# A hybrid decoder step on eight cores: order of the two branches, of the first value tiles, of the gate exponentials and of the last tile

## The edit

In all five engine programs the test of the core's parity is inverted, so that the even role is the body of the `If` and the odd role that of the `Else`. In role a, V starts at the fourth row tile instead of the sixth, the first exponentials stand among the G groups, and those of head 1 among the steps that heads() does later. In role b the parts of the prefix are placed one unit earlier, the M groups take another order, with the last transpose among them, the order of V's tiles is another, and two weight blocks wait for row loads. In both roles the last stage takes the 64-row tile second to last. The same inversion in the other four engines' blocks is left out below.

```diff
@@ -312,31 +313,33 @@
         logit(0)
         logit(1)
         self.add("decay", 0)
-        aux = {U - 3: [("own1", 0)], U - 1: [("own1", 1)]}
+        aux = collections.defaultdict(list)
         for p in range(1, len(nt)):
             x, y, z = range(first[p], first[p] + 3)
-            for k, items in enumerate([[("pre1", x), ("pre1", y), ("pre2", x, 0)], [("pre2", x, 1)],
+            for k, items in enumerate([[("pre1", x)], [("pre1", y), ("pre2", x, 0)], [("pre2", x, 1)],
                                        [("pre1", z), ("pre2", y, 0)], [("pre2", y, 1)],
                                        [("pre2", z, 0)], [("pre2", z, 1)]]):
-                aux[8 * (p - 1) + k] = items
+                aux[8 * (p - 1) + k - 1] = items
+        aux[U - 3].append(("own1", 0))
+        aux[U - 1].append(("own1", 1))
+        for item in aux[-1]:
+            self.do(item)
         for u, (hf, h, dk) in enumerate(self.units):
-            turn = u % 8 == 7 and u + 1 < U
-            if turn:
+            if u % 8 == 6 and u + 2 < U:
                 self.add("alr_pre", hf + 1, banks=(self.dbank(),))
             if u + 2 < U and u % 8 < 6:
                 logit(u + 2)
-            if turn:
+            self.add("KP", u, banks=(self.dbank(),), blk=h)
+            if u % 8 == 7 and u + 1 < U:
                 logit(u + 1)
                 logit(u + 2)
-            self.add("KP", u, banks=(self.dbank(),), blk=h)
             if u + 1 < U:
                 self.add("decay", u + 1)
             if u > 0:
                 self.add("kd_tr", u - 1, banks=(self.bank(4),))
             self.add("KPe", u)
-            for item in aux.get(u, []):
+            for item in aux[u]:
                 self.do(item)
-        self.add("kd_tr", U - 1, banks=(self.bank(4),))
         self.blk = 3
 
     def own_and_m(self):
@@ -356,8 +359,15 @@
         for _ in range(2):
             for it in ms.pop(0):
                 self.do(it)
-        for m in range(32):
-            self.add("M", m, banks=(self.dbank(),))
+        first, second = [2 * dc for dc in range(16)], [2 * dc + 1 for dc in range(16)]
+        self.m_order = first[:2]
+        for x in range(14):
+            self.m_order += [second[x], first[x + 2]]
+        self.m_order += second[14:]
+        for m, k in enumerate(self.m_order):
+            self.add("M", k, banks=(self.dbank(),))
+            if m == 0:
+                self.add("kd_tr", len(self.units) - 1, banks=(self.bank(4),))
             for _ in range(2 if len(ms) > 32 - m else 1):
                 if ms:
                     for it in ms.pop(0):
@@ -382,14 +392,14 @@
         self.add("own1", 1)
         for i in range(nt):
             self.do(("own2", i, 0))
-            if i >= 5:
-                v(order.pop(0))
             self.do(("own2", i, 1))
             if i + 2 < nt:
                 self.add("own1", i + 2)
-            if i == 1:
+            if i == 0:
                 self.add("rm")
                 self.add("w_split")
+            if i >= 3:
+                v(order.pop(0))
             for x in range(3):
                 if third[x] == i:
                     self.do(("alr_own", x))
@@ -402,13 +412,17 @@
         self.do(("lg", 0, 1, 2))
         for ti in small:
             v(ti)
-        for item in [("g1", 0, 0), ("g1", 0, 1), ("g2", 0, 0), ("g2", 0, 1), ("p3",)]:
-            self.do(item)
+        self.do(("g1", 0, 0))
+        self.do(("g1", 0, 1))
+        self.add("p3")
         for g2 in range(2):
             b = self.next_blk()
             for j in range(2):
                 for i in range(3):
                     self.add("G", 0, 2 * g2 + j, i, banks=(self.dbank(),), blk=b)
+                    if (g2, j, i) == (0, 1, 0):
+                        self.do(("g2", 0, 0))
+                        self.do(("g2", 0, 1))
         b = self.next_blk()
         for dk in range(2):
             for i in range(3):
@@ -420,15 +434,16 @@
             for dk in range(2):
                 self.add("Q", 0, i, dk, banks=(self.dbank(),), blk=b)
                 self.do(lg.pop(0))
-        for it in gates:
-            if it[0] != "lg":
+        self.do(("g1", 1, 0))
+        self.do(("g1", 1, 1))
+        prep = self.prep(0)
+        self.pend = [prep[:2], prep[2:3], [("g2", 1, 0)], [("g2", 1, 1)]] + [[it] for it in prep[3:-2]] + [prep[-2:]]
+
+    def catch_up(self):
+
+        if self.pend:
+            for it in self.pend.pop(0):
                 self.do(it)
-        self.pend = self.prep(0)
-
-    def catch_up(self):
-
-        if self.pend:
-            self.do(self.pend.pop(0))
             if not self.pend:
                 self.smp_ready = 1
                 self.add("smp_first")
@@ -477,7 +492,8 @@
                 todo = mix
             b = self.next_blk()
             k = 0
-            groups = [("V", h, t) for t in range(1, R.NCH)] + [("V", h, 0), ("V", h, R.NCH)]
+            part = list(range(1 + R.NFULL, R.NCH))
+            groups = [("V", h, t) for t in [1, 2, 3] + part + [4, 5, 6, 0] + list(range(7, 1 + R.NFULL)) + [R.NCH]]
             if R.NPRE:
                 groups += [("MV", h, 0), ("MV", h, 1)]
             for item in groups:
@@ -626,19 +642,20 @@
             for ti in range(R.NO):
                 self.add("D", p, ti, 0, banks=(held[ti] if ti < 4 else self.nbank(8),), blk=b)
             rest = [self.next_blk() for _ in range(3)]
-            for ti in range(R.NO):
+            self.last = list(range(R.NO - 2)) + [R.NO - 1, R.NO - 2]
+            for x, ti in enumerate(self.last):
+                before = self.last[x - 1]
                 for g in range(1, 4):
                     self.add("D", p, ti, g, banks=(self.nbank(8),), blk=rest[g - 1])
-                    if g == 1 and ti >= 1:
-                        self.add("fin_a", ti - 1)
-                if ti >= 1:
-                    self.add("fin_b", ti - 1, 0)
-                    if ti < R.NO - 1:
-                        self.add("fin_b", ti - 1, 1)
-            self.add("fin_a", R.NO - 1)
-            self.add("fin_b", R.NO - 2, 1)
-            self.add("fin_b", R.NO - 1, 0)
-            self.add("fin_b", R.NO - 1, 1)
+                    if g == 1 and x:
+                        self.add("fin_a", before)
+                if x:
+                    self.add("fin_b", before, 0)
+                    self.add("fin_b", before, 1)
+            ti = self.last[-1]
+            self.add("fin_a", ti)
+            self.add("fin_b", ti, 0)
+            self.add("fin_b", ti, 1)
         self.held_blk = rest[0] - 1
 
     def build(self):
@@ -987,7 +1004,7 @@
             group(bk[0], 16, tn, lambda kc: L.alrw[:, kc, :], lambda kc: L.nT[:, kc, t0:t0 + tn], KC, 4)
         elif kind == "M":
             dc, kh = a[0] // 2, a[0] % 2
-            q.wait_ge(*drained("kd_tr", len(P.units) - 1))
+            q.wait_ge(*drained("kd_tr", len(P.units) - (1 if kh else 5)))
             group(bk[0], 128, 512, lambda tl: L.xnp[0:R.PT[tl][1], tl, dc * 128:(dc + 1) * 128],
                   lambda tl: L.KDt[0:R.PT[tl][1], tl, kh * 512:(kh + 1) * 512], R.NPRE)
         elif kind == "lg":
@@ -1021,8 +1038,8 @@
         elif kind == "MV":
             h, dk = a
             blk = block(st.blk)
-            q.wait_ge(*drained("M", 30))
-            q.wait_ge(*drained("M", 31))
+            for m in reversed(P.m_order):
+                q.wait_ge(*drained("M", m))
             group(bk[0], 128, 512, lambda kc: L.Mt[h][:, kc, dk * 128:(dk + 1) * 128], lambda kc: blk[:, kc, :], KC)
         elif kind == "kt":
             h, tiles = a
@@ -1467,7 +1484,7 @@
         elif kind == "fin_a":
             ti, = a
             m = R.OUT[ti][1]
-            q.wait_ge(S.red8, ti + 1)
+            q.wait_ge(S.red8, P.last.index(ti) + 1)
             go(C.st8[0:m, ti, 5:6], C.st8[0:m, ti, 4:5], AF.Ln, scale=1.0 / D, bias=EPS).then_inc(S.act_own, q.one())
             q.settle()
             go(C.st8[0:m, ti, 6:7], C.st8[0:m, ti, 5:6], AF.Exp, scale=-0.5).then_inc(S.rstd8, 1)
@@ -1918,14 +1935,14 @@
         elif kind == "fin_a":
             ti, = a
             m = R.OUT[ti][1]
-            q.wait_ge(S.sq8, R.NO + 3 * (ti + 1))
+            q.wait_ge(S.sq8, R.NO + 3 * (P.last.index(ti) + 1))
             dve.tensor_reduce(out=C.st8[0:m, ti, 4:5], in_=C.st8[0:m, ti, 0:4], op=ALU.add, axis=AX.X).then_inc(S.red8, 1)
         elif kind == "fin_b":
             ti, hf = a
             m = R.OUT[ti][1]
             x = L.z[ti][0:m, hf * 1024:(hf + 1) * 1024]
             q.wait_ge(S.gfin, 16)
-            q.wait_ge(S.rstd8, ti + 1)
+            q.wait_ge(S.rstd8, P.last.index(ti) + 1)
             for g in (2 * hf, 2 * hf + 1):
                 q.wait_ge(*drained("D", len(parts) - 1, ti, g))
             stt(x, x, C.st8[0:m, ti, 6:7], L.gfin[0:m, hf * 1024:(hf + 1) * 1024], ALU.mult, ALU.mult).then_inc(S.zf, 1)
@@ -2153,7 +2171,7 @@
             self.xbuf = [0, 1, 2, 3, 4, 0, 1, 4, 0] + [(i + 1) % 2 for i in range(len(R.TILES))]
         else:
```

(50 more changed lines are left out.)

## The program it belongs to

```python
n = rmsnorm(x, norm_mix_g)
proj = n @ w_in
cb, cc, ch, q, k, v, g, a_lr, gate_a, gate_b = jnp.split(proj, SPLIT_POINTS, axis=-1)
uc, conv_new = causal_dwconv(cc * ch, conv_prev, conv_mix_w)
y_a = (cb * uc) @ w_conv_out
logg = jax.nn.log_sigmoid((a_lr @ w_gate_up + b_gate)) / GATE_TAU
o, S = gla_chunked(q * GLA_DK ** -0.5, k, v, logg, gla_prev, chunk)   # decayed linear attention, by head
y_b = (rmsnorm(o, gla_norm_g) * jax.nn.silu(g)) @ w_gla_out
h = x + (jax.nn.sigmoid(gate_a) * y_a + jax.nn.sigmoid(gate_b) * y_b) @ w_o
a, gt = jnp.split(rmsnorm(h, norm_ffn_g) @ w_ffn_up, 2, axis=-1)
gc, ffn_new = causal_dwconv(gt, ffn_prev, ffn_conv_w)
y = rmsnorm(h + (jax.nn.silu(gc + ffn_conv_b) * a) @ w_ffn_down, final_norm_g)
```

## Where the time went without the edit

| what | us |
|---|---|
| median of 3 runs | 2577.09 (2571.55 to 2954.04) |
| the profiled execution | 2569.59 |
| its span, slowest core (4) | 2567.9 |
| spans of the even cores 0, 2, 4, 6 | 2565.7, 2562.0, 2567.9, 2565.6 |
| spans of the odd cores 1, 3, 5, 7 | 2503.8, 2523.0, 2508.9, 2523.9 |
| core 4: TensorE busy | 2459.5 (96%) |
| core 4: VectorE, ScalarE busy | 1051.1 (41%), 671.3 (26%) |

### One profiled run, no edit

The page is one execution under the profiler, slowest core; times in us unless marked ns, Lnnn a source line. Parts: engine busy times, 40 slices in busy tenths (PEclk is TensorE's granted clock), DMA queues, the critical chain, the costliest instruction groups (busy, mean ns, idle before and its releaser), DMA issues.

```text
span 2567.9 us, 37820 instructions; the slowest of 8 cores (2503.8 to 2567.9 us)
## 1 busy us (share of the span) xinstructions
PE 2459.5 (96%) x14012; PEld 1287.6 (50%) x14012; DVE 1051.1 (41%) x2054; ACT 671.3 (26%) x1320; POOL 150.8 (6%) x285
## 2 busy tenths in 40 slices
PE   2799999999999999999999999999999999999997
PEld 1354444444555555555544555455545554554553
DVE  4513444346544222222223544544433453345357
ACT  3324444434111221100012532112201220220134
POOL 0000000000000000000000000000000000000000
PEclk9999999999999999999999999999999999999999
DMA  8333353634777667633254333333135324433344
GB/s 210 71 60 66 75 148 84 155 75 93 179 189 184 148 163 175 164 64 66 45 135 66 67 66 71 66 62 60 38 67 93 66 46 68 86 64 60 64 85 156
DMA packets 85461, 250.38 MB, mean 98 GB/s; under 512 B 8180, under 2 KB 10340, under 8 KB 82694
## 3 DMA queue, kind: packets, MB, share of 16 engines
q0 software_dynamic: 40464, 144.79, 32.5%
q1 hardware_dynamic: 44808, 103.08, 12.1%
HBM read 345.72 MB, written 46.52 MB: 153 GB/s over the span
## 4 chain that ended last, share of the span: by engine, by line
PE 92%; DVE 2%; DMA 2%; issue 2%; ACT 1%; SPq 0%; DVEq 0%; ACTq 0%
PE ps L915 87%; DMA a_xb<-xo 1%; PE ps L1102 1%; PE ps L1095 1%; PE ps L1071 1%; PE ps L1082 1%; PE ps L928 1%; DMA a_S<-sgla 1%; DVE a_nT L1493 0%; PE ps L941 0%; PE ps L1079 0%; ACT L1224 0%; ACT a_Ao L1224 0%; DMA a_A<-a_A 0%; PE ps L1183 0%
## 5 line engine op out<-in xcount | busy, mean ns | idle before, releaser
L915 PE MATMUL ps<-a_nT,ring 128*128 128x406 bf16 (+3 forms) x4224 | 753.8, 336 | 5.4 <-ACT a_ogT L1224 5.3
L915 PE MATMUL ps<-a_n2T,ring 128*128 128x406 bf16 (+1 forms) x4224 | 727.6, 334 | 0.0
L915 PEld LDWEIGHTS ps<-a_nT,ring 128*128 128x128 bf16 x4224 | 406.2, 97 | 332.2 <-issue 23.6
L915 PEld LDWEIGHTS ps<-a_n2T,ring 128*128 128x128 bf16 x4224 | 408.5, 97 | 318.1 <-issue 1.6
L915 PE MATMUL ps<-ring,a_actb 128*128 128x512 bf16 (+1 forms) x1728 | 358.3, 380 | 0.0
L2104 POOL DMA_DIRECT2D ring<-wflat x280 | 149.9, 546 | 2330.0 <-PE ps L915 2280.9
L915 PEld LDWEIGHTS ps<-ring,a_actb 128*128 128x128 bf16 (+1 forms) x1728 | 159.2, 99 | 198.0 <-issue 13.0
L1493 DVE TENSOR_TENSOR a_z<-a_z,ps 128x512 f32<-128x512 f32 x216 | 147.3, 686 | 251.3 <-PE ps L915 249.6
L1496 DVE TENSOR_SCALAR a_gc<-a_gte,sb_cst 128x404 f32<-128x404 f32 (+3 forms) x176 | 66.7, 379 | 368.7 <-ACT a_gte L1224 368.6
L1499 DVE SCALAR_TENSOR_TENSOR a_gc<-a_gte,sb_cst,a_gc 128x404 f32<-128x404 f32 (+3 forms) x352 | 188.3, 535 | 37.4 <-DVE a_gc L1499 0.5
L1224 ACT ACTIVATE a_asb<-ps 128x406 bf16<-128x406 f32 (+1 forms) x132 | 66.8, 506 | 517.1 <-PE ps L915 517.1
(11 more groups left out here) (128 smaller groups left out, 1422.3 us busy)
## 6 DMA issues: line engine op xcount, KB each, us to landing
ring<-wflat POOLq DMA_DIRECT2D x272, 512.0 KB, 7.4
a_S<-sgla SPq DMA_DIRECT2D x64, 512.0 KB, 5.4
o_glas<-a_S SPq DMA_DIRECT2D x64, 512.0 KB, 4.1
a_xb<-xo SPq DMA_DIRECT2D x9, 1024.0 KB, 20.6
a_z<-xo SPq DMA_DIRECT2D x9, 1024.0 KB, 19.3
y<-a_z SPq DMA_DIRECT2D x18, 512.0 KB, 2.7
o_glap<-a_U SPq DMA_DIRECT2D x4, 512.0 KB, 3.2
ring<-wflat POOLq DMA_DIRECT2D x8, 256.0 KB, 8.3
```

Source lines behind the costliest of these rows:

```text
L915: ins = pe.matmul(ps[p0:p0 + M, b, 0:N], lhsT=lhs(kc), rhs=rhs(kc), start=kc < split, stop=kc >= kcn - split)
```

## Timing with the edit

The kernel now needs 0.9% less time.

The changed kernel takes 2551.93 us (median), the kernel before 2574.55 us in the same comparison: a ratio of 0.991, 95% interval 0.9893 to 0.9927, about 23 us less. The prediction was 2554 us with a range of 2540 to 2569 us. In some executions one die runs at a lower granted clock and is slower; the ratios and intervals and all times of the experiments leave these out (the two medians here change by at most 1 us without them), and two of the experiments keep only two executions and no interval.

The account below looks back on a forecast made before the run. The prediction took the even cores' programs as the bound, with TensorE busy 96% of the span. Savings of 10 to 12, 3, 8 and 2 us summed to about 24 us, giving 2554 us, range 2540 to 2569 us.

Parts of the forecast that it names:

- The even cores set the time: Whole kernel: only shortening the even programs (2562 to 2568 us) counts, until the odd ones (2504 to 2524 us) catch up.
- The odd cores were to lose some 15 us: Start of the odd cores: without the early loads they lose perhaps 15 us, but have 40 us or more in hand.
- Earlier loads: Start of the even cores: with the branches exchanged their loads go ahead of the neighbour's, 10 to 12 of 18 us.
- a jump at the end: End of the even program: a jump there may cost a few us of the sum of about 24 us.
- Earlier V: Ahead of L915: V two tiles earlier fills TensorE's waits for transposed tiles, 3 of 6.3 us.
- Exponentials, 8 us for two waits: Gate groups: moving and spreading exponentials frees ScalarE, removing most of the 5.3 us and 4.5 us waits, together 8 us.
- The second wait: TensorE's 4.5 us wait on a_kT: spreading head 1's gates should remove most of it; counted within the 8 us.
- The 64-row tile second to last: Last stage: the short tile's longer eviction hides behind a full tile's matmuls, saving an estimated 2 us.

## Review

### Why the prediction came out right, and which of its terms did not

The measured gain is about 23 us (19.9 us in the mean span of the even cores), and no single part of the change makes it. Three parts of nearly the same size carry it: the exchanged branches, the exponentials moved among the gate groups, and the order of V's tiles in the heads. Exchanging the branches alone took the mean span of the even cores from 2565.3 to 2556.7 us, and putting them back in the changed kernel cost 6.0 us; both figures already have the longer end in them. Putting head 0's exponentials back made their stretch 7.0 us longer. Putting V's old order back made its stretch 9.5 us longer, and the mean of all profiles with the old order is 6.6 us above that of those with the new one (377.3 and 370.7 us). Starting V two tiles earlier brings the first gate group forward by 3.5 us or a little more. By stretches of the even cores, 11.1 us came up to the first gate group, 6.5 in the gate groups, 6.8 between the first sample matmul and the conv state and 0.9 from there to the last matmul; 1.0 was lost ahead of the sample matmuls and 4.4 at the end. Taken one by one the parts add up to more than the whole; how they overlap was not tried.

**The even cores set the time.** Right: they end at 2543 to 2551 us, the odd ones at 2495 to 2499 us, and in no profiled execution did an odd core come last. The odd cores were to lose some 15 us by the later loads: they are 12.0 us longer than with the branches put back (2496.8 and 2484.8 us on the mean). What was done for the odd role alone was not run by itself.

**Earlier loads, 10 to 12 us, less a few us for a jump at the end.** Right in size. Alone, the exchange started the first gate group 8.8 us earlier and ended the last VectorE operation 11.6 us earlier. The way to the number was partly luck. The prediction started from 18 us and took some off for competing loads, but the 18 us were core 4's alone: on the mean of the even cores the first full tile came 9.6 us earlier (22.6 and 13.0 us) and the second 7.0 us. Of this the load's own issue, 11.5 us before and 4.1 us after, explains 7.4 us, with no need of the neighbour. The jump at the end cost 2.5 us alone and 4.9 us in the whole change. The Trainium skill says in "Runtime: NRT & Kernel Launch", section Instruction fetch mechanics, that prefetch is sequential and that a taken branch to a target outside its window stalls for a fetch. The traces agree: 2.80 us for the first issue of the program that falls through, 5.45 to 5.99 us for one that jumps, 9 packets of instructions in the first 9 us of the core that jumps and none on the other, and 9 instead of 3 packets at the end.

**Earlier V, 3 us.** Right in size (3.5 us or a little more), though the prediction saw only half of what happens. The 6.4 us of waiting for transposed tiles went, but with V used up sooner the wait for the rows of the low-rank gate grew from 4.0 to 9.7 us. What is left comes from shorter waits ahead of the transposes, 27.6 instead of 31.4 us.

**Exponentials, 8 us for two waits.** Half right. The wait on the gate groups' evictions fell from 5.3 to 0.6 us, and the stretch shrank by 6.5 us, more than the wait; the rest fits the granted clock, 0.83 from 130 to 140 us on core 0 before, just behind that wait, and 1.00 after. The second wait, on the copy of the transposed keys, was to go as well and did not: 4.5 us before, on the first of these copies, and 4.3 us after, on the second, with another 0.9 us behind it. The step that failed is that spreading head 1's exponentials frees ScalarE. The timeline of ScalarE on core 4 after the change shows what they bring along:

```profile
187.55 1.28 ACT L1241 ACT_TABLE_LOAD   x1
188.85 1.23 ACT L1241 ACTIVATE a_Ao<-a_Bo 128x1232 f32<-128x1232 f32 x1
...
191.41 1.28 ACT L1241 ACT_TABLE_LOAD   x1
192.71 0.51 ACT L1241 ACTIVATE a_ogT<-ps 128x406 bf16<-128x406 f32 x1
193.24 1.28 ACT L1241 ACT_TABLE_LOAD   x1
194.53 1.23 ACT L1241 ACTIVATE a_Ao<-a_Bo 128x1232 f32<-128x1232 f32 x1
...
197.10 1.28 ACT L1241 ACT_TABLE_LOAD   x1
198.39 0.51 ACT L1241 ACTIVATE a_ogT<-ps 128x406 bf16<-128x406 f32 x1
198.80 1.02 ACT L1241 ACTIVATE a_kT<-ps 128x1024 bf16<-128x1024 bf16 x1
```

Between two gate evictions ScalarE loads its tables for the exponentials and back again. Four loads of 1.28 us stand here, where the block of four exponentials before needed one load behind it, and the copy of the keys waits behind them all. That this alone keeps the wait was read from the trace and not tried.

**The 64-row tile second to last, 2 us.** Wrong: putting the old order back changed the stretch from the last matmul to the end from 18.3 to 18.5 us. The step that failed is that a full tile's matmuls would hide the short tile's longer evictions at no cost. They only put VectorE behind: on core 4 after the change its first addition of the last tile starts 2.1 us after TensorE's last matmul has ended at 2532.39 us, behind the short tile's additions and the scaling of the tile before.

```profile
2529.06 2.98 DVE L1510 TENSOR_TENSOR a_zx<-a_zx,ps 64x512 f32<-64x512 f32 x4
...
2531.96 2.47 DVE L1516 SCALAR_TENSOR_TENSOR a_z<-a_z,sb_st,a_gfin 128x1024 f32<-128x1024 f32 x2
...
2534.46 0.69 DVE L1510 TENSOR_TENSOR a_z<-a_z,ps 128x512 f32<-128x512 f32 x1
```

**What was left out.** The new order of V's tiles was taken for a matter of the odd role, but it stands in the heads' code, which both roles run. Its 6.8 us, read as the difference of the stretch before and after, are the largest thing the sum missed. They cover what it counted too high: up to the first gate group 13 to 15 us were counted and 11.1 came; of the 8 us for the exponentials 5.5 came, with the 1.0 us lost right behind them; and the end lost 4.4 us instead of gaining 2, the jump having been named but not put into the sum. So the total of 24 us was right because these errors cancel, which is luck.

### What to carry to other kernels

Where two roles share a program, look at which one the critical core runs: the role that falls through issued its first transfer about 3 us sooner and its second row load 7 us sooner, and here its first gate group started 9 us earlier, less 2.5 to 5 us for the jump at its end. Take the size of such a gap from all the cores and not from the slowest one: 18 us on core 4 were 9.6 us on the mean. Before spreading work of ScalarE among other work, count the table loads that each alternation brings. And when steps are reordered, set the length of the matmul groups between two dependent steps against the VectorE work that must finish there; short tiles are poor cover.

### What was not expected of the hardware

The issue of the first transfer took 3.60 us and 3.98 us in the program that jumps and 0.40 us in the one that falls through, on top of starting 2.8 to 3.2 us later. The cost of the jump at the end was 2.5 us with the branches alone exchanged but 4.6 to 4.9 us with the rest of the change (18.5 against 13.9 us, and 18.3 against 13.4 us); why it differs was not tried. A switch of ScalarE's tables cost 1.3 us from the end of one activation to the start of the next. The Trainium skill gives 2.66 us for a switch with its drain, in "ScalarE: Activation LUTs", section What ACT_TABLE_LOAD costs; the load itself agrees at 1.28 us, but the rows show no drain beside it.
